# Order of the weight split and the convolution on VectorE in two rounds of a hybrid attention and recurrence layer

**Profiler page.** The page is one execution under the profiler, slowest core; times in us unless marked ns, Lnnn a source line. Parts: engine busy times, 40 slices in busy tenths (PEclk is TensorE's granted clock), DMA queues, the critical chain, the costliest instruction groups (busy, mean ns, idle before and its releaser), DMA issues.

```text
span 854.6 us, 16810 instructions
## 1 busy us (share of the span) xinstructions
PE 837.5 (98%) x6540; PEld 801.0 (94%) x6540; DVE 569.0 (67%) x1059; ACT 363.2 (43%) x606; POOL 201.0 (24%) x229
## 2 busy tenths in 40 slices
PE   7999999999999999999999999999999999999998
PEld 6999898889998899877999999999999999999998
DVE  5695779877667676787646888888777776222121
ACT  5636859666545565566245222222212221222121
POOL 3122213202112021121140444333443344010000
PEclk9999999999999999999999999999999999999999
DMA  8533321131110200100222233232332323233321
GB/s 227 143 91 87 101 54 35 41 81 39 41 50 17 53 26 29 50 5 23 74 87 87 74 99 98 74 98 77 94 90 82 93 73 94 86 106 100 106 57 41
DMA packets 114467, 63.73 MB, mean 75 GB/s; under 512 B 7660, under 2 KB 112878, under 8 KB 114412
## 3 DMA queue, kind: packets, MB, share of 16 engines
q1 hardware_dynamic: 112428, 59.25, 24.5%
q0 software_dynamic: 1936, 3.70, 1.8%
q10 hardware_dynamic: 48, 0.02, 0.0%
HBM read 59.85 MB, written 2.70 MB: 73 GB/s over the span
## 4 chain that ended last, share of the span: by engine, by line
PE 86%; DVE 7%; ACT 4%; issue 2%; DMA 0%; SPq 0%; POOL 0%; ACTq 0%; POOLq 0%; DVEq 0%
PE PS L1650 47%; PE PS L1819 9%; PE PS L1902 6%; PE PS L1874 4%; PE PS L1836 4%; PE PS L1778 2%; PE PS L1856 2%; PE PS L2109 2%; PE PS L1810 2%; PE PS L1708 2%; PE PS L1774 1%; PE PS L1741 1%; PE PS L1800 1%; DVE w_lo L1129 1%; PE PS L1662 1%
## 5 line engine op out<-in xcount | busy, mean ns | idle before, releaser
L693 ACT ACTIVATE w_hi<-w_raw 128x1024 fp32r<-128x1024 f32 (+2 forms) x102 | 105.5, 1034 | 291.4 <-PE PS L1650 280.8
L1129 DVE TENSOR_TENSOR w_lo<-w_raw,w_hi 128x1024 fp32r<-128x1024 f32 (+2 forms) x102 | 126.0, 1235 | 106.2 <-ACT w_hi L693 106.1
L1650 PE MATMUL PS<-x2h,w_hi 128*128 128x272 f32 x704 | 145.7, 288 | 0.0
L1650 PE MATMUL PS<-x2h,w_lo 128*128 128x272 f32 x704 | 145.7, 288 | 0.0
L1650 PE MATMUL PS<-x2l,w_hi 128*128 128x272 f32 x704 | 145.1, 288 | 0.0
L1650 PEld LDWEIGHTS PS<-x2h,w_hi 128*128 128x128 f32 x704 | 110.8, 188 | 0.1
L1650 PEld LDWEIGHTS PS<-x2l,w_hi 128*128 128x128 f32 x704 | 110.6, 189 | 0.0
L1650 PEld LDWEIGHTS PS<-x2h,w_lo 128*128 128x128 f32 x704 | 109.9, 189 | 0.0
L654 POOL TENSOR_TENSOR uct<-uct 128x512 f32<-128x512 f32 x22 | 28.4, 1293 | 165.0 <-DVE uct L1603 165.0
L1650 PE MATMUL PS<-hh,w_hi 128*128 128x272 f32 x308 | 64.2, 289 | 0.0
L1650 PE MATMUL PS<-hh,w_lo 128*128 128x272 f32 x308 | 63.8, 289 | 0.0
(11 more groups left out here) (303 smaller groups left out, 1849.2 us busy)
## 6 DMA issues: line engine op xcount, KB each, us to landing
w_raw<-in_w_up_dram SPq DMA_DIRECT2D x44, 512.0 KB, 3.8
w_raw<-in_w_in_dram SPq DMA_DIRECT2D x24, 512.0 KB, 3.9
w_raw<-in_w_down_dram SPq DMA_DIRECT2D x16, 512.0 KB, 4.1
w_raw<-in_w_out_dram SPq DMA_DIRECT2D x8, 512.0 KB, 4.1
w_raw<-in_w_down_dram SPq DMA_DIRECT2D x8, 384.0 KB, 3.9
xnat<-in_x_prompt_dram SPq DMA_DIRECT2D x4, 512.0 KB, 5.3
w_raw<-in_w_in_dram SPq DMA_DIRECT2D x4, 416.0 KB, 6.7
wq<-in_w_q_b_dram SPq DMA_DIRECT2D x8, 192.0 KB, 2.6
```

Of the source, the lines that this page charges most:

```text
L693: nc.scalar.activation(hi[:, slot % 2, 0:n], raw[:, slot % 4, 0:n], ACT.Copy).then_inc(s_hi, 1)
L1129: tt(lo[:, slot % 2, 0:n], raw[:, slot % 4, 0:n], hi[:, slot % 2, 0:n].bitcast(F32), ALU.subtract).then_inc(s_lo, 1)
L1650: last = mm(joined_half(2 * rank, j), w[:, slot % 2, cols], x[:, k0 + k, j * HT:(j + 1) * HT], start=(k0 + k == 0 and first), stop=(k0 + k ...
```

**Old kernel.**

- time, median of 3 executions: 856.37 us (855.74 to 856.46)
- profiled execution: 856.38 us, span 854.6 us
- TensorE matmul busy: 837.5 us, 98% of the span
- VectorE busy: 569.0 us, 67%
- ScalarE busy: 363.2 us, 43%
- granted TensorE clock: 9 tenths or more in all 40 slices
- chain that ended last: TensorE 86%, VectorE 7%, ScalarE 4%

**Task.**

```python
def hybrid_layer(x, ...):
    xn = rms_norm(x, g_mix_norm)
    z = xn @ w_in                                  # D_MODEL = 1024
    c_q, c_kv, k_r, u, gate_a, gate_b = jnp.split(z, IN_SPLITS, axis=-1)
    ...                                            # attention from c_q, c_kv, k_r
    u_c, lru_buf_new = causal_dwconv(u, lru_buf, lru_conv_w, lru_conv_b)   # width 4
    rec, h_last = rg_lru(u_c, h0, w_rg, b_rg, w_ig, b_ig, lru_lambda)
    mixed = jax.nn.sigmoid(gate_a) * attn + jax.nn.sigmoid(gate_b) * rec
    x = x + mixed @ w_out
    ...                                            # feed-forward with w_up, w_down
```

**Patch.** In rounds 1 and 2, the rounds of the first two U tiles, VectorE's split of item g + 2 stands ahead of the convolution instead of behind it. In round 2 it stands behind the latent copies. Round 0 and the rounds from 3 on keep their order. No instruction is added or taken away.

```diff
@@ -1492,6 +1492,8 @@
                     latent_columns(4)
                 if g == 4:
                     gated_input(0)
+                if g in (1, 2):
+                    split_item(I_IN + g + 2)
                 if kind == "U":
                     conv(n)
                 if g >= 4:
@@ -1499,7 +1501,7 @@
                 if g == 5:
                     for q in range(3):
                         lru_m2(q)
-                if g:
+                if g > 2:
                     split_item(I_IN + g + 2)
                 if g == 6:
                     lru_input(0)
```

**Predicted.** TensorE was taken to set the end, standing on small waits for VectorE, with the chain of waits through ScalarE from about 72 us. Product 3's 0.8 us gain is lost again; 856.4 + 2.4 = 858.8 us, range 857.2 to 859.9.

**After the run.** The changed kernel takes 859.87 us (median of 10 executions, 857.79 to 861.23) against 855.77 us before (855.38 to 856.78). It is slower by about 4.1 us, in the direction of the forecast and just inside its range (its upper end is 859.9), but by more than the 2.4 us that were reckoned.

A forecast was written before the change was run, and what follows sets the result against it.

The forecast's parts named there:

- Product 3, whose low half is now made sooner, wins about 0.8 us: Round 1: VectorE's low half done near 57.25, before TensorE asks at about 58.0; product 3 starts about 0.8 us earlier.
- VectorE waits for the high half: Rounds 1 and 2: late high halves delay convolutions and evacuations; last latent copy 69.6 instead of 66.57, product 4 near 69.7.
- The first half of product 4 takes 3.00 us as before: Product 4 before lru(1): 3.00 us unchanged, so lru(1) moves from 70.42 to near 72.8 us.
- The chain has no slack behind this point: Behind the recurrence's gates on ScalarE: their 2.4 us delay should reach the kernel's end in full.
- the other outcome that was weighed: ScalarE's existing waits absorb late evacuation and copy; only product 3's 0.65 us counts: 855.7 us. No separate chance given.
- The sum, +2.4 us: Whole kernel: the gates' 2.4 us delay added to 856.4 us gives 858.8 us; product 3's 0.8 us is lost again.

**Why the prediction had the direction right and the size too small.**

The main cause of the 4.1 us: by splitting ahead of the convolution VectorE waits 2.1 us in each of the two rounds for a high half that ScalarE has not made yet, the convolution and the last latent copy slide behind it, and the product that needs this copy (product 4) starts 2.57 us late, after TensorE has stood still for 3.13 us. In six of ten executions TensorE's mean clock is lower, and the profiled one of these shows why: the clock falls at the end of that stop, and the first half of the product takes 1.24 us longer. The two make 3.81 of the 3.9 us by which the profiled span grew.

- *Product 3, whose low half is now made sooner, wins about 0.8 us.* Right, and a little more: it started at 57.81 us instead of 58.82 and lost its wait. As reckoned, the gain did not outlive the next product's wait.
- *VectorE waits for the high half, and the evacuation of product 3 moves to 68.2, the last copy to 69.6, product 4 to 69.7 us.* Right: the evacuation started at 68.12, the copy ended at 69.53, the product started at 69.63. With ScalarE's high half moved ahead in the same two rounds the waits were gone and the kernel took 855.22 us, ratio 0.9993 (0.9984 to 1.0002). With the waits left in place, but the second convolution behind the copy, it took 856.03 us, ratio 1.0002 (0.9993 to 1.0011). So the loss passes through the copy and the start of product 4, not through VectorE's idle time as such.
- *The first half of product 4 takes 3.00 us as before, so lru(1), the gate product that stands in its middle, comes near 72.8 us.* Wrong; this is the step that failed. The half was priced at the duration it had behind an unbroken run of TensorE. In the profiled execution the granted clock was 1.00 until TensorE stopped and for most of the stop, and 0.50, the lower of its two levels (1.2 GHz), from the start of product 4 at 69.6 until 72.4 us. In that stretch pairs of matmuls came every 0.45 us; behind it, with the clock back, every 0.25 as before. So the half took 4.44 us instead of 3.20 (3.00 in the chain of waits), and lru(1) started at 74.07. With TensorE kept busy in the same stop the clock stayed at 0.999 to 1.000, the half took 3.07 us instead of 4.44, and the kernel 858.26 us (ratio 1.0032, 1.0021 to 1.0044).
- *The chain has no slack behind this point.* Right: the lag was 3.81 us at lru(1), 3.96 us some 73 us later, and 3.9 us in the span. So ScalarE's waits absorbed nothing, as they would have had to for the other outcome that was weighed, 855.7 us.
- *The sum, +2.4 us.* This is the size of the executions whose clock did not fall, 857.9 us or 2.1 above before, and of the kernel with TensorE kept busy in the stop, 2.4 above before. The six of ten with a mean clock of 0.996 to 0.998 took 860.3 us on the median, 4.6 above before, and pull the median of all to 859.87. That this lies inside the forecast's range, by 0.03 us, is luck: five of the ten executions lie above it. The two groups are 2.4 us apart, while the profiled execution shows 1.24 us lost in the slow half; no execution whose clock stayed up was profiled, and where the rest comes from is open.

The Trainium skill, page "TensorE: Matmul & The Clock Gate", "Part 1: The HAM clock gate", says that the array's clock is gated to half when TensorE idles. The trace agrees: the granted clock fell at the end of the stop and was 0.50 when product 4 started. Of the rise of the clock under the first matmuls it says that its moment varies from run to run, because the monitor runs freely and does not reset when the kernel starts. For a fall in the middle of a kernel the executions show a variation too, one program with a lower mean clock in 6 of 10; the reason for it no run here shows.

Round 2 carries most of the late start. With the new order in round 2 alone product 4 started 1.72 us late, after a stop of 1.36 us, and the kernel took 857.18 us (ratio 1.0017, 1.0008 to 1.0026) with the clock at 1.000 throughout. With it in round 1 alone product 4 started 0.57 us late and the time, 856.70 us, could not be told from before (0.9999 to 1.0018). The two late starts add up to 2.29 us, near the 2.67 of both together when it is set to the same time as they are (2.57 as read). The two excesses, 0.8 and 1.3 us, add up to 2.1, which is the excess of the four executions whose clock stayed up, and not to 4.1: with neither order alone was the clock seen to fall.

**What to carry to other kernels.**

VectorE worked in the order of the program here: it stood still for 2.1 us ahead of the low half although the first tap, which the convolution behind it needed, was done at 54.97 us. So before an instruction is moved ahead, see when its operands are made: if the producer runs later than the new place, everything behind it waits too, and here that was a copy which TensorE needed. Moving the producer, ScalarE's high half, forward as well removed the loss (855.22 us). A stop of TensorE should be priced twice, once by its length and once by the clock with which it comes back, which here added 1.2 us in the profiled execution; the times of this kernel fell in two groups.

**What the runs showed of the hardware that had not been expected.**

A single stop, 3.13 us in the profiled execution, behind a stretch at full clock was enough for TensorE's clock to fall there to 0.50, and the mean clock was lower in 6 of 10 executions. Three other kernels had stops of 1.36, 1.03 and 0.75 us at this place; their mean clock was 0.999 to 1.000 in all of 32 executions, as it is without a stop here (0.999 to 1.000 before). The mean clock of a whole execution all but hides the fall (0.998 against 1.000): only the windows of the stretch showed it.
